# Padded conditions and queries, modulation columns by transposes, later value products, and a moved table load

### What is the reference?

```python
m = (jax.nn.silu(cond) @ w_ada[i] + b_ada[i])          # for c and c_ctx: six shifts, scales and gates
x = x + gt1 * rms_norm(mixer(modulate(rms_norm(x, g), sh1, sc1)), g_post)
...
# differential attention: two softmaxes per head over 64 channels each
s = jnp.einsum('bqhcd,bkhcd->bhcqk', qb, k) * scale + bias[None]
a = pr[:, :, 0] - lam_full * pr[:, :, 1]
o = jnp.einsum('bhqk,bkhe->bqhe', a, v)
...
# neighbourhood attention, per chunk of queries
return gc[..., 0:1] * o_c + gc[..., 1:2] * o_s + gc[..., 2:3] * o_w
```

### What was edited?

- The condition weights become 128 columns wide: columns 0 to 3 as before, columns 4 to 127 copies of a zero column; the matmul writes 128 rows of its bank and 4 are used. The tile moves into a new `spare` tile that gate and GELU scratch share later.
- Modulation rows are turned to columns by eight transposes of 5 x 128 pieces. VectorE copies the 128 x 40 result, adds the two parts and then the bias: three instructions where there was one.
- In differential attention each half of a head's queries stands in its own 128-row tile, the other 64 rows zero (GpSimd clears them), and meets all 128 rows of the keys. The queries leave PSUM in two instructions of 64 rows (`padded_queries`) where there was one of 128.
- In neighbourhood attention the value products of a head run one turn later, with a fourth pair of buffers.
- The DMA that writes the bias table is issued in the first MLP instead of the opening stage.

```diff
...
     mod_select = sb("mod_select", [5, 2])
-    cond = sb("cond", [P, KT, 4], F32R)
     sel_rows = sb("sel_rows", [5, 2, P])
...
     cmp_bias = sb("cmp_bias", [P, 512])
-    gate_turn = sb("gate_turn", [48, SEQ])
-    gelu_in = sb("gelu_in", [P // 2, 256])
-    gelu_out = sb("gelu_out", [P // 2, 256])
-    ctx_hid = sb("ctx_hid", [P, 256])
+    spare, spare_r = with_twin("spare", [P, 1024])
+    cond = spare_r[:, :].rearrange("p (k n) -> p k n", n=P)
+    gate_turn, gelu_in, gelu_out = spare[0:48, 0:256], spare[0:HALF, 256:512], spare[0:HALF, 512:768]
+    ctx_hid = spare[:, 768:1024]
     psum = ctx.enter_context(nc.psum_tensor("psum", [P, 8, 512], F32))
...
     mod_cols = scalars(2 * 4 * KT * 2).rearrange("p (l m k n) -> p l m k n", l=2, m=4, k=KT)
+    mod_parts = scalars(5 * KT)
     stats0 = scalars(4)
...
+    da_q = [qk_cols[0], ctx_rows[:, :, :].rearrange("p t n -> p (t n)").rearrange("p (h n) -> p h n", h=KT)]
     da_v = work[:, 4096:6144].rearrange("p (t n) -> p t n", t=TT)
...
     nsa_e = [[work[:, 7168 + (2 * a + b) * 384:7552 + (2 * a + b) * 384] for b in range(2)] for a in range(3)] + [spare_e]
-    nsa_p = [[work[:, 9472 + (2 * a + b) * 384:9856 + (2 * a + b) * 384] for b in range(2)] for a in range(3)]
+    nsa_p = [[work[:, 9472 + (2 * a + b) * 384:9856 + (2 * a + b) * 384] for b in range(2)] for a in range(3)] + [[ctx_rows[:, 0, 0:384], spare[:, 0:384]]]
     pc_cols = ctx_rows[:, 0, 512:1024].rearrange("p (m n) -> p m n", m=2)
...
                         last = k == 3 and p == 1
-                        step = mm(bank(ch)[0:4, :], cond[:, k_half * 4 + k, :], part[:, k, :], k_half == 0 and k == 0 and p == 0, k_half == 1 and last)
+                        step = mm(bank(ch), cond[:, k_half * 4 + k, :], part[:, k, :], k_half == 0 and k == 0 and p == 0, k_half == 1 and last)
                 step.then_inc(*mark("chunk_used", n))
...
         def mod_to_cols(layer, m, slot):
-            w.wait_ge(*at("at_modsel"))
             w.wait_ge(*at(f"at_b_ada{slot}", layer, m))
             for ch in range(2):
                 w.wait_ge(*at("mods_row", layer, m, ch))
             bank_wait(2)
             for k in range(KT):
-                step = mm(bank(2)[:, 2 * k:2 * k + 2], mods[:, slot, k * P:(k + 1) * P], mod_select[:, :], True, True)
+                step = e.transpose(bank(2)[:, 5 * k:5 * k + 5], mods[:, slot, k * P:(k + 1) * P], ident[0:5, 0:5])
             step.then_inc(*mark("mod_turned", layer, m))
...
                 w.wait_ge(*at("qk_cols", i, 7))
+                w.wait_ge(*at("q_zeros", i, 1))
                 for c in range(2):
-                    part = slice(HALF * c, HALF * c + HALF)
                     bank_wait(4 + c)
                     for t in range(TT):
-                        step = mm(blocks(bank(4 + c), t), qk_cols[0][part, h, t * P:(t + 1) * P], qk_cols[1][part, h, 0:(t + 1) * P], True, True)
+                        step = mm(blocks(bank(4 + c), t), da_q[c][:, h, t * P:(t + 1) * P], qk_cols[1][:, h, 0:(t + 1) * P], True, True)
                     step.then_inc(*mark("score", i, h, c))
...
                     for b in range(2):
-                        pc = nsa_p[(h - 1 + par) % 3][b]
+                        pc = nsa_p[(h - 1 + par) % 4][b]
                         v = lambda t: nsa_v[:, b, t, g, HALF - par * HALF:HALF - par * HALF + P]
                         mm(bank(ob)[:, 0:SEQ], v(0), pc[:, 0:SEQ], False, False)
                         step = mm(bank(ob)[:, P:SEQ], v(1), pc[:, SEQ:3 * P], False, par == 1 and b == 1)
                 step.then_inc(*mark("o", i, j))
                 freed[ob] = ("o_lo", i, j)
-            pipelined(16, scores, None, None, turn, values)
+            pipelined(16, scores, None, None, turn, None, values)
             rows_product((slim_h, slim_l), 4, f"mix{i}", lambda n: ("o_lo", i, KT - 1), end=False)
...
                     w.wait_ge(*at("p_turned", i, h, b))
-                    if h >= 3:
-                        w.wait_ge(*at("o", i, (h - 3) // 2))
-                    act(nsa_p[h % 3][b], bank(2 + b)[:, 0:3 * P], ACT.Copy).then_inc(*mark("p_cols", i, h, b))
+                    if h >= 4:
+                        w.wait_ge(*at("o", i, (h - 4) // 2))
+                    act(nsa_p[h % 4][b], bank(2 + b)[:, 0:3 * P], ACT.Copy).then_inc(*mark("p_cols", i, h, b))
             def values(h):
                 if h % 2:
                     pair_out(i, h // 2, 4 + (h // 2) % 2)
-            pipelined(16, scores, None, None, turn, values)
+            pipelined(16, scores, None, None, turn, None, values)
             rows_product(2)
...
             w.wait_ge(*at("mod_turned", layer, m))
-            e.tensor_copy(dst, bank(2)[:, 0:2 * KT].rearrange("p (k n) -> p k n", n=2)).then_inc(*mark("mod_cols", layer, m))
+            e.tensor_copy(mod_parts, bank(2)[:, 0:5 * KT]).then_inc(*mark("mod_parts", layer, m))
+            w.wait_ge(*at("mod_parts", layer, m))
+            e.tensor_tensor(dst, view(mod_parts, 0, [[5, KT], [1, 2]]), view(mod_parts, 2, [[5, KT], [1, 2]]), add).then_inc(*mark("mod_sum", layer, m))
+            w.wait_ge(*at("mod_sum", layer, m))
+            e.tensor_tensor(dst, dst, view(mod_parts, 4, [[5, KT], [0, 2]]), add).then_inc(*mark("mod_cols", layer, m))
...
             w.wait_ge(*at("cond_tanh"))
+            e.tensor_copy(cond[:, :, 4:P], view(cond_pad, 2, [[4, KT], [0, P - 4]])).then_inc(*mark("cond_padded"))
             e.scalar_tensor_tensor(cond_full, cond_tanh, 1.0, cond_in, add, mult).then_inc(*mark("cond_steps", 0))
...
+        def padded_queries(i, n):
+            take()
+            if n == 0:
+                turn_scales(i)
+            w.wait_ge(*at("chunk_used", chunk[0] - 1))
+            w.wait_ge(*at("r_row", i))
+            for c in range(2):
+                part = slice(HALF * c, HALF * c + HALF)
+                step = e.tensor_tensor(da_q[c][part, 2 * n:2 * n + 2, :], bank(4 + n)[part, :].rearrange("p (k n) -> p k n", k=2),
+                                       view(r_row[part, :], 0, [[0, 2], [1, SEQ]]), mult)
+            step.then_inc(*mark("qk_cols", i, n))
         def projected(i):
-            for n in range(8):
-                columns_product(i, "qk_cols", (i, n), qk_cols[n // 4][:, 2 * (n % 4):2 * (n % 4) + 2, :], 4 + n % 4, n == 0)
+            for n in range(4):
+                padded_queries(i, n)
+            for n in range(4, 8):
+                columns_product(i, "qk_cols", (i, n), qk_cols[1][:, 2 * (n % 4):2 * (n % 4) + 2, :], 4 + n % 4)
...
-            pipelined(16, scores, normalize, None, None, values)
+            pipelined(16, scores, normalize, None, None, None, values)
             take(2)
...
         b_ada(0, 4, 1)
-        w.wait_ge(*at("bias_rows"))
-        load("at_table", (), table_dram.ap(), view(by_dist, P - 1, [[-1, P], [1, SEQ]]))
         tail("pool", 0)
...
                 b_ada(layer, m, slot)
+            if (layer, m, ch) == (0, 5, 0):
+                w.wait_ge(*at("bias_rows"))
+                load("at_table", (), table_dram.ap(), view(by_dist, P - 1, [[-1, P], [1, SEQ]]))
...
             if i % 3 == 0:
+                for c in range(2):
+                    w.wait_ge(*(at("q_zeros", i, 0) if c else at("root", f"mix{i}")))
+                    e.memset(da_q[c][HALF - HALF * c:P - HALF * c, :, :], 0.0).then_inc(*mark("q_zeros", i, c))
                 for part in range(2):
...
```

More of the change, by code:

```diff
@@ L86 @@
     "scalar_forgetting": ("forget_cols", "forget_steps"),
-    "vector_preparation": ("cond_steps", "cond_split", "sel_rows", "wp_lo", "diff_full0", "diff_full1", "bias_rows", "mod_cols", "pre_scale", "gate_gain", "cols_full", "diag_r", "diag", "diff_lo", "ple_lo", "ple_mixed"),
+    "vector_preparation": ("cond_steps", "cond_split", "cond_padded", "sel_rows", "wp_lo", "diff_full0", "diff_full1", "bias_rows", "mod_parts", "mod_sum", "mod_cols", "pre_scale", "gate_gain", "cols_full", "diag_r", "diag", "diff_lo", "ple_lo", "ple_mixed"),
     "vector_layer1": ("rope_scaled", "rotate_swap", "rotate_cos", "rotated", "k1_rotated", "k1_ctx", "q1_rotated", "score1_top", "recip1"),
@@ L92 @@
     "vector_forgetting": ("wf_hi", "wf_split", "forget_z", "log_forget", "fox_decay", "recip"),
-    "pool_preparation": ("cond_zeros", "wp_scaled", "pad_zeros", "pad_ones", "minus_half", "mask_zero", "mask", "v_zeros", "blk_zeros", "cmp_bias_zero"),
+    "pool_preparation": ("cond_zeros", "wp_scaled", "pad_zeros", "q_zeros", "pad_ones", "minus_half", "mask_zero", "mask", "v_zeros", "blk_zeros", "cmp_bias_zero"),
     "pool_root": ("tail_root", "mean", "root", "cols_root", "r_square", "r_fourth", "tail_sum", "tail_scaled", "tail_pow"),
```

### What did one profiled run look like?

The page is one execution under the profiler, slowest core; times in us unless marked ns, Lnnn a source line. Parts: engine busy times, 40 slices in busy tenths (PEclk is TensorE's granted clock), DMA queues, the critical chain, the costliest instruction groups (busy, mean ns, idle before and its releaser), DMA issues.

```text
span 2309.7 us, 28179 instructions
## 1 busy us (share of the span) xinstructions
PE 2202.4 (95%) x11528; PEld 1815.3 (79%) x11528; DVE 1387.0 (60%) x1952; ACT 1126.1 (49%) x1657; POOL 140.9 (6%) x252
## 2 busy tenths in 40 slices
PE   6789999999899999899999989999989999989998
PEld 4467777878668888788889878887878887978887
DVE  4675445455567555676656756665566665567654
ACT  6564334254655344464436565444555444446443
POOL 2110000002100000000020000003000000000000
PEclk9799999999999999899999999999999999979999
DMA  8845444353415656245556305555625554625553
GB/s 326 206 154 176 160 149 162 113 199 100 149 57 166 197 184 202 96 146 192 191 178 204 121 5 173 192 184 170 200 78 178 187 188 167 213 73 171 194 187 109
DMA packets 222234, 375.03 MB, mean 162 GB/s; under 512 B 6970, under 2 KB 144490, under 8 KB 221978
## 3 DMA queue, kind: packets, MB, share of 16 engines
q1 hardware_dynamic: 216218, 354.56, 46.6%
q0 software_dynamic: 5888, 18.67, 3.0%
HBM read 370.03 MB, written 3.15 MB: 162 GB/s over the span
## 4 chain that ended last, share of the span: by engine, by line
PE 62%; DVE 4%; ACT 3%; issue 1%; POOL 0%; DVEq 0%; POOLq 0%; ACTq 0%
PE psum L478 61%; DVE raw_split L1913 1%; ACT work L1636 1%; PE psum L552 0%; DVE work L2297 0%; ACT square_out L1636 0%; ACT hi L1273 0%; ACT hcols_split L1353 0%; ACT work L1826 0%; ACT square_out L1293 0%; PE psum L931 0%; PE psum L957 0%; DVE square_out L2452 0%; PE psum L1179 0%; DVE work L2305 0%
## 5 line engine op out<-in xcount | busy, mean ns | idle before, releaser
L1913 DVE TENSOR_TENSOR raw_split<-raw,hi 128x2048 fp32r<-128x2048 f32 x336 | 765.1, 2290 | 364.3 <-ACT hi L1273 363.9
L1273 ACT ACTIVATE hi<-raw 128x2048 fp32r<-128x2048 f32 x336 | 638.5, 1914 | 347.8 <-PE psum L478 249.3
L478 PE MATMUL psum<-hcols_split,hi 128*128 128x512 f32 (+1 forms) x2848 | 802.0, 354 | 4.4 <-DVE hcols_split L1967 4.4
L478 PE MATMUL psum<-hcols_split,raw_split 128*128 128x256 f32 (+1 forms) x2064 | 607.7, 294 | 0.0
L478 PE MATMUL psum<-hi,work_split 128*128 128x512 f32 x1856 | 577.4, 390 | 1.0 <-ACT mods L1308 1.0
L478 PEld LDWEIGHTS psum<-hcols_split,hi 128*128 128x128 f32 x2848 | 502.3, 190 | 87.4 <-issue 5.9
L478 PEld LDWEIGHTS psum<-hi,work_split 128*128 128x128 f32 x1856 | 348.4, 188 | 74.3 <-ACT mods L1308 1.4
L478 PEld LDWEIGHTS psum<-hcols_split,raw_split 128*128 128x128 f32 x2064 | 392.4, 190 | 10.1
L478 PE MATMUL psum<-raw_split,work_split 128*128 128x512 f32 x928 | 361.2, 389 | 0.0
L478 PE MATMUL psum<-hi,hcols_split 128*128 128x512 f32 (+1 forms) x960 | 298.6, 388 | 17.3 <-DVE hcols_split L1986 5.5
L478 PEld LDWEIGHTS psum<-hi,hcols_split 128*128 128x128 f32 x960 | 180.7, 191 | 57.0 <-issue 18.1
(11 more groups left out here) (307 smaller groups left out, 1634.2 us busy)
## 6 DMA issues: line engine op xcount, KB each, us to landing
raw<-in_mlp_w SPq DMA_DIRECT2D x128, 1024.0 KB, 5.3
raw<-in_w_ada SPq DMA_DIRECT2D x48, 1024.0 KB, 6.1
raw<-in_w_mlp_in SPq DMA_DIRECT2D x32, 1024.0 KB, 5.5
raw<-in_w_mlp_out SPq DMA_DIRECT2D x32, 1024.0 KB, 5.0
raw<-in_da_w_in SPq DMA_DIRECT2D x24, 1024.0 KB, 5.3
raw<-in_ple_gate_w SPq DMA_DIRECT2D x16, 1024.0 KB, 4.9
raw<-in_fox_w_in SPq DMA_DIRECT2D x12, 1024.0 KB, 5.3
raw<-in_nsa_w_in SPq DMA_DIRECT2D x10, 1024.0 KB, 5.3
```

What stands on the lines that cost most here:

```text
L478: return e.matmul(out_, lhs, rhs, start=start, stop=stop, skip_group_check=True)
L1273: act(hi[c % HI_SLOTS][:, :], raw[c % RAW_SLOTS][:, :], ACT.Copy).then_inc(*mark("chunk_hi", c))
L1913: e.tensor_tensor(twin(r), r, h.bitcast(F32), subtract).then_inc(*mark("chunk_lo", c))
```

### What were the times without the change?

| | us |
|---|---|
| median of 3 runs | 2310.86 |
| lowest, highest | 2305.97, 2312.67 |
| profiled execution | 2311.55 |
| its span | 2309.7 |
| TensorE matmul busy | 2202.4 (95%) |
| TensorE weight load busy | 1815.3 (79%) |
| VectorE busy | 1387.0 (60%) |
| ScalarE busy | 1126.1 (49%) |

### Did it help?

The kernel now needs 1.4% less time.

The changed kernel takes 2275.61 us, the median of 4 runs (2274.14 to 2279.86), against 2310.22 us for the kernel before, timed beside it. The ratio is 0.9855, with a 95% interval of 0.9835 to 0.9875: 34.6 us less, against 30 us forecast. The profiled execution of the changed kernel was the slowest of its four. The span of the profiled execution fell from 2309.7 to 2278.1 us, by 31.6 us, and the mean granted TensorE clock rose from 0.974 to 0.986.

What follows compares the result with a forecast made beforehand. TensorE, busy 2202.4 of 2309.7 us, was taken to set the end. Table 14 - 4, padding 6, differential attention 10, neighbourhood attention 5, VectorE -1: 30 us off 2311, so 2281 us, 2262 to 2302 in 8 of 10 cases.

Steps and rivals of the forecast that it cites:

- The table's transfer: Opening stage: moving the bias table's DMA into the first MLP gains about 14 us and costs 4 us there.
- both halves: Table's DMA: about 14 us gained on the opening's wait, and 4 us paid back in the first MLP.
- The wait that went: Opening stage: about 14 us from TensorE's wait beside the table's DMA, like idle time, and the slow clock after it.
- The pay-back: First MLP: taking in the table's DMA, mostly hidden behind five slots of weights, costs 4 us.
- Condition weights padded to 128 columns: Opening: padding costs TensorE nothing; if the fuller array holds the clock up, it gives perhaps 6 us.
- Modulation columns: Added VectorE instructions of modulation columns, queries and padding together cost 1 us on the path.
- the price that the forecast named: VectorE instructions added for modulation columns, counted with those of queries and padding: 1 us lost in all.
- Differential attention: Both differential attentions: if padded queries keep the clock, 5 us gained in each layer, 10 us in all.
- the limit: Differential attention: a better clock soon meets VectorE, already busy for 4.43 of 5 us, 4.65 at full clock.
- the end of the stage: Differential attention's tail: clock at 0.50, VectorE busy for 2.02 of 5 us, so more to give; no separate size.
- Neighbourhood attention: TensorE waits 7.1 us for ScalarE's copies of turned probabilities; running a turn later should remove about 5 us.

### Why was the prediction right, and where its terms were not?

The forecast was 2281 us, faster; measured were 2275.61 us, a gain of 34.6 us where 30 were forecast. The main cause is a wait that went: TensorE starved in the opening stage while the DMA of the bias table held the DMA engines. With that DMA put back into the opening alone, the kernel took 2290.82 us, TensorE waited 9.7 us for weights between 84 and 108 us, and the first MLP began at 132.1 instead of 121.7 us. The next causes are the neighbourhood attention (8.2 us), the differential attentions' clock (4.9 to 8.4 us) and the shorter modulation columns (about 5 us). The direction and three of the mechanisms were foreseen. That the sum came so near is in part luck, as one term that came to nothing was made up for by one that the forecast did not have.

**The table's transfer: 14 us forecast, less 4 us for the first MLP; 10.4 us measured.** The mechanism held: a wait for weights that goes, and a transfer that hides in the first MLP. The net was right by luck, as both halves were too large and their errors cancel. The wait that went is worth 10.4 us by the begin of the first MLP, and up to 11.3 us counted from the last gate before it. The pay-back does not exist: from the first product of the first MLP to the last modulation product the changed kernel takes 362.94 us with the transfer at its begin, and 363.01 us with the transfer in the opening. The transfer takes 25 us in either place. Where it stands now TensorE works longer on a chunk: 48 matmuls, 6.7 us for the second one of the first MLP, where a chunk of the opening is used up in 8 matmuls; it stayed 93 to 100% busy from 130 to 150 us.

**Condition weights padded to 128 columns: 6 us forecast, nothing measured.** This step failed: it held that a fuller array would keep the clock up in the opening. With 4 columns of weights instead of 128, and the rest of the change in place, the granted clock over the first 150 us is 0.90, as with 128, the first MLP begins at 121.4 against 121.7 us, and the kernel took 2273.82 us. In the changed kernel the matmuls behind gaps of 3.19 us at 36 us and 1.43 us at 56 us still take 0.63 us, half clock, with 128 columns. In the first MLP the padding costs 1.2 us (362.94 against 361.70 us).

**Modulation columns: counted among 1 us of added VectorE work; a gain of about 5 us measured.** This step had the wrong sign, as it looked at VectorE only. A set of matmuls with the selection matrix ran as 16 instructions in 1.91 us, a set of transposes as 8 in 0.63 us. In the opening that does not show: with the matmuls put back, the first MLP began at 121.5 us. There the price that the forecast named is real: with the three VectorE instructions TensorE's wait before the first MLP is 3.77 instead of 3.05 us, 0.7 us of the 1.3 us that the shorter set saves. In the first MLP TensorE is full, and four sets cost 5.1 us. Against the kernel before, that is the gain (5.2 us, with the price of the padded weights taken out). With the matmuls put back alone the kernel took 2285.87 us and that stretch grew by 9.7 us, since the clock also fell to half three times, for 3.4 us each, twice behind such a set and once behind other matmuls; in the kernel before it fell behind none of its four sets.

**Differential attention: 10 us forecast; 8.4 us between the two traces, 4.9 us when undone.** The mechanism held. With scores of 64 rows put back the clock in the middle of the stage is 0.51 to 0.53 instead of 1.00, a head takes 4.2 instead of 2.63 us there, and the kernel took 2283.53 us. The forecast also named the limit rightly: with the full clock VectorE is busy for 4.75 of 5 us, so that a head cannot get much shorter. What it got wrong is the end of the stage, where it saw more to gain: from the transposes beside the last scores to the output product the two attentions went from 14.1 and 14.4 to 12.3 and 13.4 us, so 2.8 of the 8.4 us came from there. TensorE waits there for other engines; the clock stood at 1.00 in the first attention now, and at 0.60 still in the second, and in the runs with padded scores it fell there in five of ten cases. It also left out a price. Padded scores take two groups of 0.82 us a head, where the two halves of 64 rows took 0.93 us together; since a head got shorter all the same, that price does not show there. The 64-row form lost 3.5 us less in the changed kernel than in the kernel before; by each attention the clock stood at half for 13.7 us in the one and 23.9 us in the other, and why that differs stays open.

**Neighbourhood attention: 5 us forecast, 8.2 us measured.** The mechanism held and the size was low. The waits for ScalarE's copies fell from 8.3 to 2.3 us, which is 6.0 us. With the value products a turn earlier again, the stretch took 69.37 us instead of 61.19 us, and the kernel 2288.50 us. The forecast took 5 of the 7.1 us that it saw; the whole wait of the products went but for 0.6 us. It left out the clock: with the earlier products it falls to half for 3.4 us behind a wait of 2.23 us, and 16 products take 3.81 instead of 2.78 us; with the later ones it stays up in five runs of five.

**The sum.** The forecast's 6 us for the padded condition weights did not come, and the columns' 5 us, which it had as a loss, stood in for them. By stretches of the traces the parts undone one at a time come to 10.4 (table) - 1.2 (padding) + 9.7 (columns) + 4.9 (queries) + 8.2 (values) = 32.0 us, against 31.6 us between the two profiled executions. That they meet is luck too: the columns' gain against the kernel before was 5.2 us and not 9.7, 4.3 us of the opening's gain were not traced to a part (3.5 of them lie ahead of the end of the second pool gate, where runs with the same instructions differ by up to 3.0 us), and 3.7 us were lost in stretches that the change does not touch. Of these, 2.6 us stand in the second layer, whose time from the last modulation product to the differential attention's scores varied from 445.8 to 448.2 us in the experiments too; in the changed kernel and four of the five experiments the clock falls there once for 3.4 us behind a gap of TensorE of 2.6 to 2.7 us; the kernel before and the run with the matmuls for the columns have the gap without the fall. The medians agree less well: undone one at a time, the parts cost 15.2, -1.8, 10.3, 7.9 and 12.9 us in the order above, 44.5 us in all against 34.6 us, and the last run was taken on another chip, where the kernel before took 2308.73 instead of 2311.03 us. So the size of each part is known to some 5 us only; that it acts, and how, its own trace shows.

### What carries over to other kernels?

A slow transfer that nobody waits for soon can still be the worst wait of a kernel: it holds the DMA engines that the weights need, so look for a stretch of full DMA share at a low rate, and issue it where TensorE works longest on a chunk in hand. A reduced clock is worth what the next engine leaves; see first how busy that engine is, and in which part of the stage the clock falls. When instructions change engine, price both engines: here eight instructions fewer on the full one outweighed two more on an engine with room. Where a clock that falls is to be put down to an edit, see first whether the same fall comes and goes in runs that do not have the edit.

### What did the runs show of the hardware?

Two products of 64 rows on different halves of the array ran side by side. Eight score instructions of 64 rows, four on each half, took 0.93 us in differential attention; eight of the same sizes on one half took 1.57 us in neighbourhood attention, both at full clock. This agrees with the Trainium skill, TensorE: Matmul & The Clock Gate, Part 3: Packing small matmuls, which says that matmuls on separate row groups of the array can run concurrently.

The clock can fall without a gap, and does not do so every time. In the first MLP, in a stream with no gap, TensorE ran at half clock for 3.4 us behind two of eight sets of 16 matmuls of 5 rows and 2 columns (1.94 us a set, in two kernels), behind two of 14 groups of four matmuls of 5 rows and 512 columns (1.98 us, in seven kernels), and behind none of 20 sets of eight transposes (0.66 us, in five kernels). In differential attention it was at half clock while it did scores of 64 rows side by side and was busy for 4.93 of 5 us. The granted clock has to be read beside the busy time, which shows nothing of either, and a single fall in a single trace is not yet the price of an edit.

The opening has a scatter of its own: with the table moved, its end stood at 121.4 to 123.9 us in five runs, three of which issue the same instructions up to there (121.7, 123.7 and 123.9 us). A part worth less than 3 us cannot be read from it in one profile.
